# Stick-breaking attention: the next pair's projection chunks stand ahead of a tile's triangle products in TensorE's queue

### What does this kernel compute?

```python
def stick_breaking_attention(q, k, v):
    for start in range(0, s_len, Q_BLOCK):          # 128 queries
        ...
        z = jnp.einsum('bqhd,bkhd->bhqk', qb, kb) * scale
        mask = s_idx[None, :] < t_idx[:, None]
        log_fail = jnp.where(mask, jax.nn.log_sigmoid(-z), 0.0)
        after = lax.cumsum(log_fail, axis=3, reverse=True) - log_fail
        log_a = jax.nn.log_sigmoid(z) + after
        a = jnp.where(mask, jnp.exp(log_a), 0.0)
        outs.append(jnp.einsum('bhqk,bkhd->bqhd', a, vb))
```

### Which lines change?

In the queue of TensorE, `pieces(p)` of tiles 1 and 3 to 11 moves from behind the values of the tile before (`pv_pair(p - 1)`) to ahead of the tile's own `tri_pair(p)`. Tiles 0 and 2 keep the old place. The other engines' queues are as before.

```diff
                     elif c < 3 and p == 6:
                         turn_v(1)
+
+                    if c < 3 and p not in (0, 2):
+                        pieces(p)
                     tri_pair(p)
                     sums_pair(p)
                     if p:
                         pv_pair(p - 1)
-                    if c < 3:
+                    if c < 3 and p in (0, 2):
                         pieces(p)
                 pv_pair(NP - 1)
```

### Where does the old version spend its time?

How to read it: one execution, slowest core, us unless ns; L and a number is a source line. 1 busy time by engine, 2 the same in 40 slices (tenths; PEclk the granted TensorE clock), 3 DMA queues, 4 the chain that set the end, 5 groups by cost and what they waited for, 6 DMA issues and landing times.

```text
span 2751.7 us, 27584 instructions
## 1 busy us (share of the span) xinstructions
PE 2503.4 (91%) x11028; PEld 1959.8 (71%) x11028; DVE 1235.3 (45%) x1206; ACT 674.1 (24%) x919; POOL 936.1 (34%) x431
## 2 busy tenths in 40 slices
PE   8978867899999999998988988795999999999979
PEld 6756545778888888887765554484888888888857
DVE  7977774242222222226635546548322222222465
ACT  3135445120000000102045556603111000110231
POOL 4422110434444443434411111044443343343353
PEclk9988988999999999999989988798999999999989
DMA  3210101211111111112100000120111111111112
GB/s 127 48 38 23 31 1 44 79 45 48 46 54 46 46 49 50 46 50 89 56 23 16 16 16 0 60 63 16 54 46 54 46 46 53 46 46 53 53 32 84
DMA packets 47791, 126.41 MB, mean 46 GB/s; under 512 B 19104, under 2 KB 19104, under 8 KB 45664
## 3 DMA queue, kind: packets, MB, share of 16 engines
q1 hardware_dynamic: 40592, 124.90, 14.7%
q10 hardware_dynamic: 7120, 0.40, 0.2%
HBM read 116.68 MB, written 8.79 MB: 46 GB/s over the span
## 4 chain that ended last, share of the span: by engine, by line
PE 67%; DVE 7%; issue 6%; ACT 5%; POOL 2%; DMA 1%; SPq 0%; POOLq 0%; DVEq 0%; ACTq 0%
PE ps L476 59%; PE ps L866 3%; DMA weight_raw<-w_out 1%; PE ps L798 1%; ACT sb_e L1266 1%; ACT sb_e L1264 1%; DVE conv_out L1479 1%; POOL branch_out L435 1%; POOL weight_hi L396 1%; ACT sb_e L1268 1%; DVE sb_softplus_lo L1803 1%; POOL weight_lo L398 1%; DVE residual L1910 1%; PE ps L841 1%; DVE sb_weights L1818 1%
## 5 line engine op out<-in xcount | busy, mean ns | idle before, releaser
L396 POOL TENSOR_TENSOR weight_hi<-weight_raw,zero_col 128x1024 fp32r<-128x1024 f32 (+1 forms) x195 | 376.5, 1931 | 1754.9 <-PE ps L476 1401.4
L476 PE MATMUL ps<-input_hi,weight_hi 128*128 128x512 f32 x1904 | 608.4, 401 | 69.9 <-DVE input_lo L1445 34.8
L476 PE MATMUL ps<-input_lo,weight_hi 128*128 128x512 f32 x2032 | 641.0, 397 | 19.2 <-DVE gate_lo L1914 17.4
L476 PE MATMUL ps<-input_hi,weight_lo 128*128 128x512 f32 x1904 | 594.8, 394 | 0.0
L398 POOL TENSOR_TENSOR weight_lo<-weight_raw,weight_hi 128x1024 fp32r<-128x1024 f32 (+1 forms) x195 | 505.0, 2590 | 15.3
L476 PEld LDWEIGHTS ps<-input_hi,weight_hi 128*128 128x128 f32 x1904 | 358.5, 192 | 159.9 <-issue 66.4
L476 PEld LDWEIGHTS ps<-input_lo,weight_hi 128*128 128x128 f32 x2032 | 389.9, 192 | 105.5 <-ACT input_lo L972 13.9
L476 PEld LDWEIGHTS ps<-input_hi,weight_lo 128*128 128x128 f32 x1904 | 363.6, 191 | 77.8
L476 PE MATMUL ps<-hidden_hi,weight_hi 128*128 128x512 f32 x864 | 231.4, 390 | 3.4 <-DVE hidden_lo L1677 3.4
L476 PE MATMUL ps<-hidden_hi,weight_lo 128*128 128x512 f32 x864 | 231.8, 390 | 0.0
L476 PE MATMUL ps<-hidden_lo,weight_hi 128*128 128x512 f32 x864 | 231.4, 390 | 0.0
(11 more groups left out here) (239 smaller groups left out, 2643.6 us busy)
## 6 DMA issues: line engine op xcount, KB each, us to landing
weight_raw<-w_ff SPq DMA_DIRECT2D x40, 512.0 KB, 3.5
weight_raw<-w_mlp SPq DMA_DIRECT2D x32, 512.0 KB, 3.6
weight_raw<-w_mlpd SPq DMA_DIRECT2D x32, 512.0 KB, 3.6
weight_raw<-w_ffd SPq DMA_DIRECT2D x20, 512.0 KB, 3.5
weight_raw<-w_out SPq DMA_DIRECT2D x16, 512.0 KB, 3.6
weight_raw<-w_in SPq DMA_DIRECT2D x16, 512.0 KB, 3.6
residual<-x SPq DMA_DIRECT2D x7, 1024.0 KB, 8.9
weight_raw<-w_qkv SPq DMA_DIRECT2D x12, 512.0 KB, 3.7
```

The source lines that it names most:

```text
L396: pool_.tensor_tensor(WH[:, slot, 0:width], raw, ZERO[:].to_broadcast([P, width]), ALU.add).then_inc(s["w_hi"], 1)
L476: last = mm(PS[:, b + 2 * c + h, :], w[:, slot, k * n + P * c:k * n + P * (c + 1)], a[:, k, h * H2:(h + 1) * H2], start=(k == first and st ...
```

### How long did it take before?

| | |
|---|---|
| time, median of 3 runs | 2753.36 us (2751.15 to 2753.69) |
| the profiled execution: its time, its span | 2753.43 us, 2751.7 us |
| PE, PEld busy (share of the span) | 2503.4 us (91%), 1959.8 us (71%) |
| DVE, ACT, POOL busy | 1235.3 us (45%), 674.1 us (24%), 936.1 us (34%) |
| 1393 to 1696 us (pairs 0 to 2, with chunks): PE busy | 259.84 us of 303 |
| 1696 to 1785 us (pair 3, no chunks): PE busy | 63.29 us of 89 |

### Did it help?

Change in run time: +1.4%.

The changed kernel takes 2789.77 us (median of 4 runs, 2786.12 to 2793.37), against 2753.12 us of the kernel before: 1.0138 times as long, 95% interval 1.0126 to 1.0150, 37 us slower. The profiled execution took 2793.37 us, its span is 2791.7 us.

The account below looks back on a forecast made before the run. TensorE was taken to bound the three chunk-carrying pairs, busy about 260 of 303 us. About 6.6 us lost per pair, 20 us, less perhaps 3 won back, gave plus 17 us: 2770 us, range 2754 to 2786.

Parts of the forecast that it names:

- The chunks of even tiles wait and the work behind them is displaced: Even tiles from 4: chunks wait for their bank, TensorE idles; 2.2, 2.1, 1.3, 1.0 us lost at tiles 6, 4, 8, 10.
- the sum: Three chunk-carrying pairs: 20 us lost at even tiles, perhaps 3 us of split waits won back, plus 17 us.
- Odd tiles are close to neutral: Odd tiles: same TensorE products between scores in another order, road through ScalarE, softplus and added sums as long; no loss counted.
- The displaced work at tile 4: Tile 4: same gap as tile 6, TensorE idle before the chunks, displaced products done afterwards; about 2.1 us lost.
- The strongest way to the other side: VectorE and ScalarE run ahead during chunks; gaps shrink, nearly all 11 us of split waits won; about 2745 us (faster: 0.12).

### Why was the prediction right in its direction and too small?

The prediction was 2770 us, a range of 2754 to 2786, and 0.75 for slower. The kernel took 2789.8 us: slower, as forecast, by 37 us instead of 17, and outside the range.

The main cause of the measured outcome is that TensorE, which takes its queue in order, now stands idle ahead of chunks whose PSUM bank is not free, and ahead of one set of transposes that comes later, with products that are ready queued behind them, and runs most of the chunks behind each such gap at half clock. In the three pairs of heads that carry chunks, 25.7 us of the 40.05 us that the trace gained are idle time of TensorE (38.3 to 64.0 us), and 14.35 us are the same products at a lower clock (251.8 to 266.15 us of busy time). Two steps of the prediction failed: it took the odd tiles' move to be neutral, and it counted a gap as its own length, with nothing for the clock.

Point by point:

- **The chunks of even tiles wait and the work behind them is displaced: right, and at tile 6 of the right size.** With the even tiles' chunks alone moved the kernel took 2777.5 us (1.0099 times before). At tile 6 the wait for the copied values rose from 0.50 to 2.48 us; with spare products that hold the clock in that gap, the tile's stretch was 2.0 us a pair longer than before, where 2.2 us had been forecast. At tile 8 the loss was 1.9 us a pair (1.3 forecast), at tiles 10 and 11 together 2.0 (1.0 forecast for tile 10); there most of it is the clock, since the starts of the twelve chunk products spread over 1.3 us more a pair at tile 8 and 1.6 more at tile 10.
- **The clock: a term that the sum put at nothing, and one of the two steps that failed.** The sum counted a gap as its own length. After the gap of 2.48 us at tile 6 the granted clock was 0.50, that is 1.2 GHz in place of 2.4, over the next stretch of 3 us, and the twelve chunk products came 0.43 us apart instead of 0.23; it was so at four tiles in each of the three pairs. Spare products that nobody reads, put into the gaps of tiles 4 and 6, made the kernel 9.7 us faster; in the trace they won 13.6 us on these two tiles. The Trainium skill's page "TensorE: Matmul & The Clock Gate" (Part 1: The HAM clock gate) says of this clock that "the default state is throttled, and activity releases the throttle"; the trace agrees, with 1.00 in tile 4's gap and chunks once the spare products run there, and 0.50 behind the gap without them.
- **Odd tiles are close to neutral: wrong, the other step that failed.** It compared the order of the products between one tile's scores and the next, and found the road through ScalarE and VectorE as long as before. It left out what hangs on tile 3's triangle besides the next scores: VectorE's added sums, behind them in VectorE's queue the split of tile 4 and the evacuation of the new values, for which tile 4's transposes wait. With the odd tiles' chunks alone moved the kernel took 2772.5 us (1.0077 times before, 20.9 us more), and in its trace all of the lost time was at tile 4.
- **A collision of two other engines, which the prediction did not price.** Tile 3's chunk ends a unit of the projection, and that end starts GpSimd's split of the next weights. The chunk ends earlier now, VectorE's cast for tile 4 comes later, and the two meet: the cast took 2.46 us instead of 0.28, ending 0.15 us after GpSimd's subtraction, and the transposes waited 2.45 us. With tile 3's chunk alone put back, the cast took 0.28 us again, the wait was gone, and the kernel took 2782.5 us. With GpSimd's split cut to 64 columns, which leaves most of that work out, the changed kernel took 2765.1 us and the kernel before 2745.8: the change then costs 19.4 us instead of 36.6. Of these 17 us, 3.2 in the traces are a clock that fell less often behind an equal wait at tile 10, which no run ties to GpSimd. The Trainium skill's page "SBUF — State Buffer" (Who interferes with whom) says that a VectorE cast can enter a mode in which it needs the ports that it shares with GpSimd, and that the second of the two to issue blocks fully until the first is done. The cast that starts 0.06 us after GpSimd's subtraction and ends just behind it agrees with that.
- **The displaced work at tile 4, 2.1 us a pair in the forecast: about right, but hidden by the collision.** In the changed kernel the transposes came so late that ScalarE had long ended the softplus ahead of the copy, and the chunks waited only 0.78 us for it. With tile 3's chunk put back they waited 2.06 us, where the kernel before had 0.22, and the tile's stretch was 10.3 us longer than before in three pairs, instead of 17.1. Of these, 4.1 us are the chunk products at the slower clock (their starts spread over 3.6 to 4.2 us instead of 2.6), which leaves some 2 us a pair, an estimate. Holding the clock in that tile's gaps instead, with the collision left in, won 7.6 of the 17.1 us; no run did both.
- **The strongest way to the other side.** It held that the waits of the triangle for the split softplus, 11.1 us, would be won. They were, down to 0.6 us, and it gave nothing: the time came back as waits of the chunks, 9.8 us for the copied values, 9.2 and 4.5 us for the evacuations.

What stays open: the profiled run with the odd tiles alone was some 8 us shorter than that kernel's other runs, so its trace explains 14 of the 21 us of its median. And the stretches come from one profiled execution of each kernel, in which the clock did not always do the same behind the same wait: behind the 1.50 us at tile 10 the chunks were slow in all three pairs of the changed kernel and in none with the even tiles' chunks alone moved. No run says why.

### What carries over to other kernels?

Before work is moved ahead of a wait in an in-order queue, look at what that work itself waits for at its new place: here it waited for a PSUM bank that came free later than the operands of the products that it was moved ahead of. Price a gap on TensorE as its length plus what the products behind it lose at half clock: behind the gaps of 2.5 to 3.1 us here that was 1.0 to 2.2 us for twelve products each time, behind gaps of 1.5 us only sometimes. And follow what the moved work releases on every engine: its earlier end started GpSimd's work on top of VectorE's.

### What did the runs show of the hardware that had not been expected?

- A gap of 2.48 us in TensorE's products, behind 8.2 us in which it was busy for 7.27 at a granted clock of 1.00, was followed by a granted clock of 0.50 over 3 us; with 18 spare products of 128 columns in that gap (and 12 of 384 columns two tiles earlier), the granted clock was 1.00 from ahead of the first to behind the second. Adding products that nobody reads made the kernel 9.7 us faster.
- A gap of the same length did not always have the same effect: of the gaps of 1.50 us ahead of tile 10's chunks, all three were followed by slow products (starts over 4.2 us for twelve) in the changed kernel, one of three with GpSimd's split cut, and none with the even tiles' chunks alone moved (2.6 us).
- A VectorE cast of 256 columns took 2.46 us beside a GpSimd subtraction and 0.28 us alone; a cast of 1024 columns at tile 8 took 2.17 us beside it and 0.68 alone. In the kernel before, the meeting was at VectorE's subtraction of 1024 columns, 2.79 against 1.23 us, and there GpSimd's own subtraction, which started before VectorE's had ended, took 3.25 us, where it took 2.38 at tile 4.
